# Low parts of the projection weights on VectorE in place of GpSimd, in a two-block transformer kernel

### What is the reference?

```python
def hybrid_layer(x, mem, ...):
    h = rmsnorm(x, norm_g)
    proj = h @ w_in                       # lat, kpe, conv, qm, gate, r
    ...
    y = r_attn * (o_attn @ w_br_attn) + r_conv * (o_conv @ w_br_conv) + r_mem * (o_mem @ w_br_mem)   # br
    return x + y @ w_out                  # wo

def second_block(x, ...):
    xn = rms_norm(h, norm1_g[layer])
    proj = xn @ w_in[layer]               # wf (forget gates), v2, qk2
    ...
    h = h + mixed @ w_out[layer]          # wo2
    h = h + peer_ffn(...)                 # its queries: xc @ wq
```

### What was edited?

GpSimd makes the low parts of the first two units and of the units of the expert queries (`wq`), no others. VectorE makes the rest: what falls due after a projection's step goes on a list, and is made when VectorE comes to the next projection's step in STEPS. The posts of the convolution that were held back for the start of a head are also emitted ahead of every fourth convolution part.

```diff
     conv_ns = []
+    late = []
+
+    def late_posts():
+        while late:
+            post("conv", *late.pop(0))
 
     def conv_part(c):
 
+        if c % 4 == 1:
+            late_posts()
         conv_ns.append(tile("conv", c, KD, P, True))
...
-    late = []
-
-    def late_posts():
-        while late:
-            post("conv", *late.pop(0))
...
                 elif s[0] == "proj":
                     for u in split_after.get(s[1], []):
-                        low_weights(u)
                         lows = u + 1
                         kind, i, _ = PROJ[UNITS[u]]
+                        if kind == "wq":
+                            low_weights(u)
...
+            def low_weights(u):
+                loads, n = PROJ[UNITS[u]][2], unit_size(u)
+                dve.wait_ge(s_whi, u + 1)
+                dve.wait_ge(s_wlo, u)
+                V.tensor_tensor(flat(u, 1)[:, 0:n], ring[:, loads[0] % NW, 0:n], flat(u, 0)[:, 0:n].bitcast(F32),
+                                ALU.subtract).then_inc(s_wlo, 1)
+
+            unsplit = []
             for s in STEPS:
+                if s[0] == "proj":
+                    while unsplit:
+                        low_weights(unsplit.pop(0))
+                    unsplit += [u for u in split_after.get(s[1], []) if PROJ[UNITS[u]][0] != "wq"]
                 if s[0] in ("norm", "rope", "O", "post"):
                     settle()
```

### Where does the old version spend its time?

The page is one execution under the profiler, slowest core; times in us unless marked ns, Lnnn a source line. Parts: engine busy times, 40 slices in busy tenths (PEclk is TensorE's granted clock), DMA queues, the critical chain, the costliest instruction groups (busy, mean ns, idle before and its releaser), DMA issues.

```text
span 2354.1 us, 29797 instructions
## 1 busy us (share of the span) xinstructions
PE 2275.4 (97%) x9712; PEld 1769.8 (75%) x9712; DVE 1298.8 (55%) x2403; ACT 900.9 (38%) x1419; POOL 1166.2 (50%) x817
## 2 busy tenths in 40 slices
PE   7999999999989999999999999999999999999998
PEld 5666666677767676778788888888887888888887
DVE  4265433214731456379788667322222888888887
ACT  3555543335643444333333333322223333333333
POOL 3342022234434222337777788888830656555563
PEclk9999999999999999999999999999999999999999
DMA  6555123334512111222444466666644999999996
GB/s 219 184 175 185 59 83 98 103 90 134 179 64 90 46 46 36 65 88 73 124 145 145 142 146 143 147 147 140 112 108 134 324 322 357 354 350 359 351 355 244
DMA packets 208210, 392.32 MB, mean 167 GB/s; under 512 B 56160, under 2 KB 131936, under 8 KB 207872
## 3 DMA queue, kind: packets, MB, share of 16 engines
q1 hardware_dynamic: 151296, 323.89, 42.0%
q0 software_dynamic: 56832, 67.45, 11.4%
HBM read 330.21 MB, written 61.01 MB: 166 GB/s over the span
## 4 chain that ended last, share of the span: by engine, by line
PE 68%; DVE 3%; issue 1%; ACT 1%; DMA 1%; POOL 0%; DVEq 0%; SPq 0%; POOLq 0%; ACTq 0%
PE bank L1291 28%; PE bank L1302 21%; PE bank L1077 11%; PE bank L1099 2%; PE bank L1234 2%; PE bank L1205 1%; PE bank L1270 1%; PE bank L1218 1%; DVE low L1750 0%; DVE h_low L1772 0%; ACT staged L1344 0%; DMA tail<-hidden_of_last_block,low 0%; DMA hidden_of_last_block<-staged 0%; DVE u_tiles_split L1920 0%; ACT blocks L1528 0%
## 5 line engine op out<-in xcount | busy, mean ns | idle before, releaser
L1291 PE MATMUL bank<-h_high,u_tiles_split 128*128 128x512 f32 x2048 | 631.9, 390 | 3.2 <-DVE u_tiles_split L1920 2.0
L928 POOL TENSOR_TENSOR u_split<-blocks,u_split 128x1024 fp32r<-128x1024 f32 (+1 forms) x115 | 282.7, 2458 | 708.3 <-ACT u_split L1437 677.3
L1077 PE MATMUL bank<-h_high,u_split 128*128 128x512 f32 (+1 forms) x1712 | 567.2, 406 | 19.6 <-DVE h_low L1772 17.9
L1302 PE MATMUL bank<-v_split,a_split 128*128 128x512 f32 x2286 | 520.3, 390 | 3.3 <-DVE a_split L2062 3.3
L1302 PEld LDWEIGHTS bank<-v_split,a_split 128*128 128x128 f32 x2286 | 430.3, 188 | 93.3 <-DVE v_split L2059 4.1
L1291 PEld LDWEIGHTS bank<-h_high,u_tiles_split 128*128 128x128 f32 x2048 | 384.5, 188 | 84.0 <-DVE u_tiles_split L1920 2.8
L1077 PEld LDWEIGHTS bank<-h_high,u_split 128*128 128x128 f32 (+1 forms) x1712 | 324.6, 190 | 109.0 <-issue 21.2
L1291 PE MATMUL bank<-h_low,u_tiles_split 128*128 128x512 f32 x1024 | 398.9, 390 | 0.0
L1920 DVE TENSOR_TENSOR u_tiles_split<-tail,u_tiles_split 128x1024 fp32r<-128x1024 f32 x128 | 156.7, 1226 | 340.8 <-ACT u_tiles_split L1609 339.8
L961 POOL DMA_INDIRECT gates<-low x192 | 314.3, 1637 | 58.5 <-issue 58.5
L1077 PE MATMUL bank<-h_low,u_split 128*128 128x512 f32 (+1 forms) x728 | 288.8, 397 | 0.0
(11 more groups left out here) (201 smaller groups left out, 2475.2 us busy)
## 6 DMA issues: line engine op xcount, KB each, us to landing
tail<-in_uT SPq DMA_DIRECT2D x128, 512.0 KB, 3.7
tail<-in_v SPq DMA_DIRECT2D x128, 512.0 KB, 5.6
gates<-blocks SPq DMA_DIRECT2D x32, 768.0 KB, 5.8
tail<-gates SPq DMA_DIRECT2D x128, 192.0 KB, 5.5
kept_hidden<-tail SPq DMA_DIRECT2D x96, 192.0 KB
tail<-kept_hidden SPq DMA_DIRECT2D x96, 192.0 KB, 5.6
blocks<-in_r SPq DMA_DIRECT2D x24, 512.0 KB, 4.1
blocks<-in_conv SPq DMA_DIRECT2D x16, 512.0 KB, 4.3
```

The lines of the kernel that those rows point to most:

```text
L928: nc.gpsimd.tensor_tensor(flat(u, 1)[:, 0:n], ring[:, loads[0] % NW, 0:n], flat(u, 0)[:, 0:n].bitcast(F32), ALU.subtract).then_inc(s_wlo, 1)
L1077: last = mm(ps[0:m, :], flat(u, part)[:, k * m:(k + 1) * m], x, start=(k == 0 and j == 0), stop=(k == nk - 1 and j == 2))
L1291: last = mm(bank[slot % 2][:, :], U4[:, slot, w, k, :], x[:, k, :], start=(k == 0 and x is hh and w == 0), stop=(k == KD - 1 and w == 1))
L1302: done = mm(bank[2 + 2 * tb + dh][:, :], A2[:, slot, wa, tb * P:(tb + 1) * P], V2[slot // 2][:, slot % 2, wv, dh * T:(dh + 1) * T], start= ...
```

### How long did it take before?

| | |
|---|---|
| time, median of 3 | 2350.3 us (2348.09 to 2352.65) |
| profiled execution, its own time | 2355.86 us |
| its span | 2354.1 us |
| TensorE matmul busy | 2275.4 us (97%) |
| VectorE busy | 1298.8 us (55%) |
| ScalarE busy | 900.9 us (38%) |
| GpSimd busy | 1166.2 us (50%) |
| granted TensorE clock, mean | 0.987 |

### What did the forecast say?

TensorE was taken to bound the part before the expert loops. Start 4.3 + forget 2 + branches 3 + attention chains 1 - GpSimd waits 2 gave plus 8 us, 2358 us, 8 times in 10 within 2348 to 2370.

### Faster or slower?

The edit hardly moved the run time (+0.41%).

| | before | after |
|---|---|---|
| time, median of 11 runs each | 2352.65 us (2345.26 to 2356.18) | 2361.08 us (2358.12 to 2365.57) |
| ratio to the kernel before | | 1.0041, 95% interval 1.0028 to 1.0054 |
| profiled execution, its own time | 2355.86 us | 2361.17 us |
| its span | 2354.1 us | 2359.4 us |
| VectorE busy | 1298.8 us | 1341.4 us |

The kernel became slower by 0.41%, by the ratio about 9.6 us (the two medians are 8.4 us apart). The two profiled executions are 5.3 us apart. So a trace is read here for where single stalls stand, and the total is taken from the repeated executions.

A forecast was written before the change was run, and what follows sets the result against it.

The forecast's parts named there:

- What bounds it, and what could be won: Before the expert loops: TensorE busy 92 to 99%, only about 4 us idle for GpSimd's low parts, so little to win.
- The start: Third unit's low part, behind the angles on VectorE, ends at 42.0 us; TensorE wants it at 37.7: plus 4.3 us.
- The forget post: Low part of the unit after the forget projection, behind the forget scan, ends near 709.9, wanted at 707.8: plus 2 us.
- The branch stage: 24 branch projections: low parts wait for post operations and some low parts of y; 0.1 to 0.2 us each, 3 us.
- Elsewhere a projection of 5.46 us hides 1.23 us of VectorE; I take 1 us: Outside start, forget and branches: each projection hides VectorE's low part; plus 1 us for chains delayed in attention.
- waits that go: TensorE's waits on GpSimd's low parts disappear, giving 2 us back.
- The strongest way to the other side: Branch stage minus 5 us, attention chains minus 6, start and forget plus 6: 2345 us; faster by over 0.2%: chance 0.13.

### Why was the prediction right, and which terms were off?

The kernel took 0.41% more time (ratio 1.0041, interval 1.0028 to 1.0054, about 9.6 us), where 8 us more were forecast. The main cause is the place of four low parts in VectorE's in-order stream, behind long work of its own: TensorE waited 4.16, 0.46, 1.89 and 1.50 us for them, and behind two of the waits it ran at a lower clock. With only these four low parts on VectorE and all others on GpSimd the kernel took 2360.81 us, ratio 1.0041, the same loss. With these four back on GpSimd and 117 on VectorE the ratio was 1.0015; what stayed shows in that trace as 2.6 us in the branch stage and 1.2 us at the next gate unit. The convolution posts, which the change also moved, cost nothing that the traces show: where they and the branch low parts alone differed from the kernel before, the stretches ahead of the branch stage were within 0.2 us of it.

- **What bounds it, and what could be won.** The prediction said that TensorE bounds these stages and waited only some 4 us for GpSimd's low parts, so a faster engine for them could win little. Right. It then gave 2 us back for those waits, and that was wrong: the wait of 1.7 us at the start is for a low part that stays on GpSimd, and 2.3 us for branch low parts became 3.0 us for VectorE's.
- **The start.** The third projection unit's low part was said to stand behind the rope angles and to come 4.3 us too late. TensorE waited 4.16 us. Behind the wait the clock was 0.50 for 5 us, and the stretch grew by 5.2 us in the trace. Giving that low part alone back to GpSimd took the kernel from 2361.08 to 2356.49 us. 1.7 us of the stretch came back near 100 us: there the granted clock was 0.77 over 6 us before, 0.73 and 0.75 in the kernels with four low parts and with this one given back, and 1.00 in the change and in the kernel with the four alone. Only kernels with the stall had this, but that the stall brought it is not shown.
- **The forget post.** VectorE's scan for the forget gates was said to hold up the low part behind it by 2 us. The stretch grew by 1.8 to 2.4 us where that low part is on VectorE and by 0.0 where it isn't. Right. It is the low part of the second value unit, two projections behind the forget projection.
- **The branch stage.** Predicted 3 us for 24 low parts that stand behind one or two gate operations. The delay of a unit was near the forecast: 2.8 us from copy to low part in the units around 610 us, where 2.9 was said. The stage grew by 1.2 us in the change's own trace, less than half of the forecast, and by 1.6 to 2.6 us in the three other kernels that have these low parts on VectorE. With them alone moved it grew by 2.4 us, and the whole kernel's ratio of 1.0002 (0.9987 to 1.0017) is too wide to show that. Right in direction, too large in size.
- **The step that missed: "Elsewhere a projection of 5.46 us hides 1.23 us of VectorE; I take 1 us".** In the stage of the gates it did not hide. One low part stood behind four gate products and four low parts of outputs, 5.4 us of VectorE work; another stood behind the first four low parts of outputs. TensorE waited 1.89 and 0.46 us, ran at a clock of 0.60 over the 4 us behind the longer wait, and the stage grew by 4.5 us in all three kernels that had these low parts on VectorE. What stands ahead of each low part in VectorE's order was worked out for the angles and the forget post, and not for these.
- **What was left out everywhere: the clock.** The prediction summed waits alone. The waits at the start, the gates and the forget post add to about 8 us. The stretches around them add to 11.5 us, and less the 1.7 us that came back to 9.8 us, with the branches 11.0 us, against 9.6 us measured (6.6 to 12.7 by the interval). This sum leaves out stretches that came out shorter by their clock. With all of them the change's trace is only 5.3 us longer than the one of before, so the sum shows where the loss stands, and not its size to a microsecond.

So the total was near partly by luck. Forecast were 4.3 (start) + 2 (forget) + 3 (branches) + 1 (elsewhere) - 2 (waits that go) = 8.3, taken as 8 us. The trace of the change has 3.5 (5.2 less 1.7) + 1.8 + 1.2 + 4.5 (gates) and no gain = 11.0 us. The missed gates and the gain that did not come add 5.5 us; start, forget and branches came 2.8 us smaller. The spread load of VectorE, 42.6 us more busy, is not shown to cost anything beyond the places named.

The strongest way to the other side, that uncontended VectorE operations shorten the branch stage and the attention chains by 11 us, did not come. In the branch stage one VectorE operation did fall from 1535 to 692 ns when GpSimd no longer made low parts beside it, but it is followed by the low part that used to be GpSimd's.

### What carries over to other kernels?

When work moves to an engine that goes through one ordered list, look at every place where it lands behind a long run of that engine's own work, and compare the end of that run with the moment at which the bottleneck wants the result. Here four places of 121 were enough for the whole loss, and with them put right the kernel was still no faster than before (ratio 1.0015): the GpSimd time that was saved was worth nothing. Price a stall of the matmul engine at more than its length where the granted clock falls behind it.

### What did the runs show of the hardware that was not expected?

A wait of only 1.89 us on a TensorE that had been busy was followed by a clock of 0.60 over 4 us, and of 0.57 in the kernel with four alone. From the copy of one high part to the next, around that wait, it took 9.22 us where it had taken 5.43. A wait of 4.16 us was followed by 5 us at 0.50. At the forget post a wait of 1.50 us was followed by full clock, and in the kernel with four alone one of 2.09 us too. So the length of the wait alone did not decide: 1.89 us cost clock and 2.09 us did not.

Stretches in which two kernels do the same work still differed between traces, through spells of lower clock that fell in one execution and not in another. From 713 to 1099 us the kernel with only the branch low parts on VectorE was 4.7 us shorter than the one before, though nothing was changed in it there. Two single traces of this kernel can't tell 5 us apart by their spans.
